# Turned values, weight splits and norm sums in another order, and an output that starts as a copy of x

## What was changed

In the GLA and HGRN2 branches the values of one head are turned, copied and signalled by themselves (`turned`, a bank of their own for the second head) instead of both heads together. Several `upto` and `weigh` calls and the bounds of the HGRN2 gate (`bounds`) stand elsewhere in the order of ScalarE and VectorE. For the closing norm the sum of 15 squared blocks is multiplied with ones between the two units of the last projection, the last squared block is added by a second matmul into the same bank, and a root of one column stands two blocks ahead of the end. Main memory's out_y is first written with x by a transfer from main memory to main memory; VectorE only scales the six parts, and GpSimd issues six transfers that add them to out_y.

```diff
--- before.py
+++ after.py
@@ -338,6 +338,12 @@
 
             return ((br0_hi, br0_lo), (br1_hi, br1_lo))[m % 2] if m < 4 else (br1_hi, br1_lo)
 
+        def turned(v):
+
+            if v == 0:
+                return ps[:, 2:4, 0:P], ps[0:3 * TS, 4, 0:P]
+            return ps[:, 7, 0:2 * P].rearrange("p (a c) -> p a c", a=2), ps[0:3 * TS, 7, 2 * P:3 * P]
+
         def heads_before(i, nv):
             return (i, i * 2) if nv == 2 else (i + 4, i + 8)
 
@@ -356,9 +362,6 @@
                     for half in range(2):
                         ks = slice(half * 8, half * 8 + 8)
                         sp.dma_start(mem[:, ks], t["mem"][:, ks]).then_inc(S(f"mem_landed{half}"), 16)
-            for n, (k, width) in enumerate(Y_PARTS):
-                sp.wait_ge(S("y_ready"), n + 1)
-                sp.dma_start(t["out_y"][:, k:k + width], acc[:, k:k + width]).then_inc(S("y_stored"), 16)
             sp.wait_ge(S("y_stored"), 16 * len(Y_PARTS))
 
         @block.gpsimd
@@ -592,8 +595,13 @@
 
 
             wait_block(pool, "glu", WT - 1)
-            load(x_res[:], t["x"], "res_landed")
+
+            load(t["out_y"], t["x"], "res_landed")
             pool.wait_ge(S("a_stored"), 16)
+            pool.wait_ge(S("res_landed"), 16)
+            for n, (k, width) in enumerate(Y_PARTS):
+                pool.wait_ge(S("y_ready"), n + 1)
+                pool.dma_start(t["out_y"][:, k:k + width], acc[:, k:k + width], accum_op=ALU.add).then_inc(S("y_stored"), 16)
 
         @block.scalar
         def _(act):
@@ -808,12 +816,12 @@
 
                 return w, wv
 
-            def split_values(i, nv, vals):
-                w, _ = heads_of(i, nv)
-                w("vt")
-                for tt in range(2):
-                    f(vals[2][:, tt], ps[:, 2 + tt, 0:nv * P], ACT.Copy, "g_vT")
-                f(vals[2][0:3 * TS, 2], ps[0:3 * TS, 4, 0:nv * P], ACT.Copy, "g_vT")
+            def split_values(i, nv, vals, v):
+                _, wv = heads_of(i, nv)
+                wv("vt", v + 1)
+                by_token, of_samples = turned(v)
+                f(vals[2][:, 0:2, v * P:(v + 1) * P], by_token, ACT.Copy, "g_vT")
+                f(vals[2][0:3 * TS, 2, v * P:(v + 1) * P], of_samples, ACT.Copy, "g_vT")
 
             def distances(i, nv):
                 w, _ = heads_of(i, nv)
@@ -855,13 +863,11 @@
 
 
             u0 = UNIT["cr", 0]
-            upto(u0 + 2)
+            upto(u0 + 4)
             act.wait_ge(S("g_params"), 48)
             wait_block(act, "cr", 0)
             act.wait_ge(S("tab_kept"), 128)
             f(g_r[:], ps[0:GLA_RANK, bank(("cr", 0)), 0:T], ACT.Copy, frees(("cr", 0)))
-            act.wait_ge(S("lb_shift"), 1)
-            f(g_lb[:, 2], g_lb[:, 1], ACT.Exp, "lb_exp")
             for i in range(4):
                 vals = c_values
                 u0 = UNIT["ck", i]
@@ -877,6 +883,9 @@
                 act.wait_ge(S("c_w"), i + 1)
                 f(g_t[:, 3], g_t[:, 1], ACT.Ln, "c_l1", bias=1.0)
                 upto(u0 + 4)
+                if i == 0:
+                    act.wait_ge(S("lb_shift"), 1)
+                    f(g_lb[:, 2], g_lb[:, 1], ACT.Exp, "lb_exp")
                 wait_block(act, "ck", i)
                 f(g_k[:], out_of(("ck", i)), ACT.Copy, frees(("ck", i)))
                 upto(u0 + 6)
@@ -889,7 +898,7 @@
                     act.activation(vals[1][:, v, 0:T], out_of(("cv", 2 * i + v)), ACT.Copy)
                     f(behind(vals[1][:, v]), twice(out_of(("cv", 2 * i + v))), ACT.Copy, frees(("cv", 2 * i + v)))
                     upto(u0 + 9 + 2 * v)
-                split_values(i, 2, vals)
+                split_values(i, 2, vals, 0)
                 upto(u0 + 12)
                 gate("D", 4 * i)
                 upto(u0 + 13)
@@ -897,6 +906,7 @@
                 upto(u0 + 14)
                 wait_block(act, "cg", 2 * i)
                 f(vals[3][:, 0], out_of(("cg", 2 * i)), ACT.Exp, "g_ge", scale=-1.0)
+                split_values(i, 2, vals, 1)
                 upto(u0 + 16)
                 wait_block(act, "cg", 2 * i + 1)
                 f(vals[3][:, 1], out_of(("cg", 2 * i + 1)), ACT.Exp, "g_ge", scale=-1.0)
@@ -951,7 +961,7 @@
                 distances(i, 1)
                 upto(u0 + 11)
                 gate("C", 2 * i)
-                split_values(i, 1, vals)
+                split_values(i, 1, vals, 0)
                 upto(u0 + 13)
                 wait_block(act, "hg", i)
                 f(vals[3][:, 0], out_of(("hg", i)), ACT.Exp, "g_ge", scale=-1.0)
@@ -1050,6 +1060,8 @@
 
             for n in range(KT):
                 upto(END["out", n] + 4)
+                if n == KT - 2:
+                    f(sd[:, 0:1], eps[:], ACT.Sqrt, "norm_sd")
                 wait_block(act, "out", n)
                 key = ("out", n)
                 if n >= 2:
@@ -1059,6 +1071,7 @@
                     act.wait_ge(S("o_lo"), KT)
                 f(acc[:, n], out_of(key), ACT.Copy, frees(key), scale=norm_cols[:, 1, n:n + 1])
             act.wait_ge(S("norm_summed"), 3)
+            act.wait_ge(S("norm_sd"), 4)
             f(sd[:], ps[:, 2, 0:T], ACT.Sqrt, "norm_sd", scale=1.0 / D_MODEL, bias=eps[:])
 
         @block.vector
@@ -1171,17 +1184,19 @@
             upto(9)
             for k in range(8, KT):
                 split_memory(k)
-            upto(END["ek", 0])
+            upto(END["ek", 0] + 1)
             gated(1)
             dve.wait_ge(S("a_square"), 1)
             sg(dve.reciprocal(st_den, st_den), "a_inverse")
 
-            def conv(i):
+            def conv(i, lows=()):
                 wait_taken(dve, "dx", i)
                 link(dve.tensor_copy(d_xs[:, :, 0:3], d_cbuf[:, i]))
                 xp, xs = xc[:, 0:SEQ], by_seq(xc)
                 for j in range(4):
                     w = d_cols[:, j, i:i + 1]
+                    if j in lows:
+                        upto(lows[j])
                     if j == 0:
                         bias = d_cols[:, 4, i:i + 1]
                         link(ts(xp, d_xp[:, 0:SEQ], w, bias, ALU.mult, ALU.add))
@@ -1286,8 +1301,9 @@
                     weigh("E", 2 * i - 1)
                 if i:
                     upto(END["bE", 2 * i])
-                    conv(i)
+                    conv(i, {2: END["bE", 2 * i] + 1} if i == 1 else ())
                 if i == 1:
+                    upto(END["bE", 2] + 2)
                     weigh("E", 2)
                 if i:
                     upto(before + 3)
@@ -1425,7 +1441,7 @@
                 if half:
                     wv("up", half)
                 else:
-                    w("vT", 3, 3)
+                    dve.wait_ge(S("g_vT"), 2 * (heads_before(i, nv)[1] + nv))
                     w("kT", 2, 2)
                     second, third = slice(TS, 2 * TS), slice(2 * TS, 3 * TS)
                     v, high = vals[2][second, 2], g_vm[second, 0:nv * P]
@@ -1465,16 +1481,19 @@
                     sg(low(lo[:, br, :], vals[4][:, v:v + 1], 1.0, hi[:, br, :]), "g_lo")
 
 
+            def bounds():
+
+                dve.wait_ge(S("lb_exp"), 1)
+                link(dve.reciprocal(g_lb[:, 3], g_lb[:, 2]))
+                link(mul(g_lb[:, 3], g_lb[:, 3], g_lb[:, 2]))
+                link(sub(g_lb[:, 0], g_lb[:, 3], g_lb[:, 3]))
+                link(ts(g_lb[:, 1], g_lb[:, 0], -1.0, 1.0, ALU.mult, ALU.add))
+
             weigh("E", 15)
+            upto(UNIT["cr", 0] + 4)
             dve.wait_ge(S("d_stored"), 32)
             dve.wait_ge(S("g_params"), 48)
             sg(sub(g_lb[:, 1], g_lb[:, 0], g_lb[:, 0]), "lb_shift")
-            upto(UNIT["cr", 0] + 3)
-            dve.wait_ge(S("lb_exp"), 1)
-            link(dve.reciprocal(g_lb[:, 3], g_lb[:, 2]))
-            link(mul(g_lb[:, 3], g_lb[:, 3], g_lb[:, 2]))
-            link(sub(g_lb[:, 0], g_lb[:, 3], g_lb[:, 3]))
-            link(ts(g_lb[:, 1], g_lb[:, 0], -1.0, 1.0, ALU.mult, ALU.add))
             for i in range(4):
                 vals = c_values
                 u0 = UNIT["ck", i]
@@ -1519,6 +1538,8 @@
                 upto(u0 + 23)
                 low_outputs(i, 2, vals, br0_hi, br0_lo)
                 weigh("D", 4 * i + 2)
+                if i == 0:
+                    bounds()
                 upto(u0 + 26)
 
 
@@ -1590,7 +1611,7 @@
                          in_pair.unsqueeze(1).unsqueeze(3).to_broadcast([P, 4, 2, 16])))
                 sg(stt(a_K[:, 0], diagonal, a_d[:, i:i + 1], a_K[:, 0], ALU.mult, ALU.add), "a_K")
 
-            def block_states(i):
+            def block_states(i, lows):
                 b = i % 2
                 dve.wait_ge(S(f"a_tab{b}"), 32 * (i // 2 + 1))
                 if i == 0:
@@ -1612,6 +1633,7 @@
                     row = a_m[:, k].rearrange("p n q -> p (n q)")
                     ins = dve.tensor_tensor_scan(row, decay, row, 0.0, ALU.mult, ALU.add)
                 link(ins)
+                upto(lows)
                 mul(a_t1[:], a_m[:], cos)
                 link(mul(a_t2[:], a_m[:], sin))
```

(57 more changed lines are left out.)

## The program it belongs to

```python
h = rmsnorm(x, norm_pre[l])
p = split_cols(h @ w_in[l])
...
oc, gs = gla_branch(p["c_q"], p["c_k"], p["c_v"], p["c_r"], ...)
od, lh, cb = rglru_branch(p["d_x"], ...)
...
pb = jnp.einsum("ntcw,cwd->ntcd", branches, w_branch[l])
gate = jax.nn.sigmoid(h @ w_merge[l]).reshape(n, t, N_BRANCH, D_MODEL)
merged = jnp.einsum("ntcd,ntcd->ntd", gate, pb)
x = x + rmsnorm(merged @ w_out[l], norm_post[l])
```

## Where the time went without the edit

| | |
|---|---|
| time, median of 3 | 1904.7 us (1902.25 to 1908.6) |
| the profiled execution's own time | 1904.32 us |
| its span in the profile | 1902.5 us |
| TensorE busy, matmul / weight load | 1863.3 us (98%) / 1816.2 us (95%) |
| VectorE busy | 1257.2 us (66%) |
| ScalarE busy | 908.7 us (48%) |
| GpSimd busy | 423.8 us (22%) |
| moved by DMA | 350.62 MB, mean 184 GB/s |

### One profiled run, no edit

How to read it: one execution, slowest core, us unless ns; L and a number is a source line. 1 busy time by engine, 2 the same in 40 slices (tenths; PEclk the granted TensorE clock), 3 DMA queues, 4 the chain that set the end, 5 groups by cost and what they waited for, 6 DMA issues and landing times.

```text
span 1902.5 us, 39138 instructions
## 1 busy us (share of the span) xinstructions
PE 1863.3 (98%) x16422; PEld 1816.2 (95%) x16422; DVE 1257.2 (66%) x2228; ACT 908.7 (48%) x1338; POOL 423.8 (22%) x712
## 2 busy tenths in 40 slices
PE   7999999999999999999999999999999999999996
PEld 6999999999999999999999999998999999999996
DVE  8555559877766667666788888885556555544544
ACT  7533335554544544545656556663333333433442
POOL 5677778678700000000000000001000000000000
PEclk9999999999999999999999999999999999999998
DMA  6877765555554454545444555556544544655542
GB/s 253 320 273 238 254 221 183 191 174 178 181 189 167 162 192 144 192 145 204 158 164 161 168 179 170 170 166 217 173 168 164 191 159 148 208 167 166 167 167 83
DMA packets 91664, 350.62 MB, mean 184 GB/s; under 512 B 11776, under 2 KB 12176, under 8 KB 87904
## 3 DMA queue, kind: packets, MB, share of 16 engines
q1 hardware_dynamic: 77040, 280.53, 43.9%
q0 software_dynamic: 11568, 47.50, 7.0%
q10 hardware_dynamic: 2880, 20.09, 2.8%
HBM read 321.15 MB, written 26.92 MB: 183 GB/s over the span
## 4 chain that ended last, share of the span: by engine, by line
PE 68%; POOL 17%; DMA 7%; DVE 4%; issue 3%; ACT 1%; SPq 0%; ACTq 0%; POOLq 0%; DVEq 0%
PE ps L1699 67%; POOL st_t L372 4%; POOL st_wide L372 3%; POOL w_scratch L369 2%; POOL st_w L372 2%; POOL st_tab L372 2%; DMA st_w<-in_a_c 1%; DMA w_scratch<-st_wide 1%; DMA st_w<-in_a_b 1%; DVE w_lo L1079 1%; DMA raw<-in_w 1%; POOL st_z L372 1%; DMA tab_scratch<-st_t 1%; POOL st_a L372 1%; DMA st_w<-in_a_h 1%
## 5 line engine op out<-in xcount | busy, mean ns | idle before, releaser
L1699 PE MATMUL ps<-h_hi,w_hi 128*128 128x288 f32 x2960 | 882.0, 299 | 10.5 <-ACT h_hi L603 3.9
L1079 DVE TENSOR_TENSOR w_lo<-raw,w_hi 128x1024 fp32r<-128x1024 f32 x522 | 654.7, 1266 | 333.7 <-ACT w_hi L603 330.6
L1699 PE MATMUL ps<-h_hi,w_lo 128*128 128x288 f32 x2960 | 871.6, 295 | 0.0
L1699 PE MATMUL ps<-h_lo,w_hi 128*128 128x288 f32 x2960 | 866.9, 295 | 0.0
L603 ACT ACTIVATE w_hi<-raw 128x1024 fp32r<-128x1024 f32 x522 | 548.2, 1057 | 513.7 <-PE ps L1699 475.5
L1699 PEld LDWEIGHTS ps<-h_hi,w_hi 128*128 128x128 f32 x2960 | 554.8, 188 | 19.4 <-issue 9.6
L1699 PEld LDWEIGHTS ps<-h_hi,w_lo 128*128 128x128 f32 x2960 | 555.7, 188 | 1.1
L1699 PEld LDWEIGHTS ps<-h_lo,w_hi 128*128 128x128 f32 x2960 | 556.2, 188 | 0.3 <-DVE h_lo L1079 0.2
L1699 PE MATMUL ps<-br_hi,w_hi 128*128 128x288 f32 x640 | 192.1, 300 | 0.0
L1699 PE MATMUL ps<-br_hi,w_lo 128*128 128x288 f32 x640 | 188.8, 295 | 0.0
L1699 PE MATMUL ps<-br_lo,w_hi 128*128 128x288 f32 x640 | 188.3, 294 | 0.0
(11 more groups left out here) (384 smaller groups left out, 2292.2 us busy)
## 6 DMA issues: line engine op xcount, KB each, us to landing
raw<-in_w SPq DMA_DIRECT2D x522, 512.0 KB, 3.9
w_scratch<-st_wide POOLq DMA_DIRECT2D x72, 128.0 KB, 3.3
a_w<-w_scratch POOLq DMA_DIRECT2D x8, 1152.0 KB, 7.7
acc<-in_kc ACTq DMA_DIRECT2D x4, 2048.0 KB, 9.3
vc<-in_vc ACTq DMA_DIRECT2D x4, 2048.0 KB, 10.0
c_S<-in_gla POOLq DMA_DIRECT2D x4, 1024.0 KB, 7.2
out_gla_s<-c_S POOLq DMA_DIRECT2D x4, 1024.0 KB, 5.1
h_S<-in_hgrn POOLq DMA_DIRECT2D x8, 512.0 KB, 4.0
```

Of the source, the lines that this page charges most:

```text
L1079: return dve.tensor_tensor(out, a, b, ALU.subtract)
L1699: return pe.matmul(out, a, b, start=start, stop=stop)
```

## Forecast, written ahead of the run

TensorE was taken to bound the kernel almost to the end; 1904.7 us less 5 for the orders and about 0 for the tail gave 1899.7 us, range 1891 to 1909 us.

## Timing with the edit

Run time stayed within half a per cent, down by 0.30%.

| | before | changed kernel |
|---|---|---|
| time, median of 18 | 1905.73 us | 1899.99 us (1899.17 to 1902.28) |
| ratio, 95% interval | | 0.9970 (0.9963 to 0.9977) |
| span of the profiled execution | 1902.5 us | 1898.6 us |
| TensorE busy, matmul / weight load | 1863.3 / 1816.2 us | 1861.3 / 1815.1 us |
| VectorE busy | 1257.2 us | 1246.3 us |

The kernel is 5.7 us faster by the medians; the spans of the two profiled executions differ by 3.9 us. The two lower rows tell that this is a difference of larger numbers: the first scaled part (the first product of the closing norm) begins 11.25 us earlier (1877.83 against 1889.08 us), and 7.4 us of that are given back between there and the end.

A forecast was written before the change was run, and what follows sets the result against it.

The forecast's parts named there:

- TensorE bounds the kernel, and an order is worth the waits it takes away: Almost to the end, weight loads 95% busy; a changed VectorE or ScalarE order gains only what it takes from TensorE's waits.
- I take 5 us off here, of at most about 9: TensorE's waits for half_out (3.2 us), copied GLA values (1.1 us) and low weight halves (5.5 us): new orders save 5 us.
- which is not touched: Start of the kernel: part of the 5.5 us of waits for low weight halves lies there and stays.
- The norm's chain gains 0.9 us: Closing norm: the square root's table load moved forward and most sums already multiplied save about 0.9 us.
- VectorE has its last product 5.8 us sooner behind the first: Tail: six additions of x leave VectorE, 5.8 us in all; the last product is ready near 1894.0 instead of 1900.4.
- Adding runs at half the rate of a plain store: Final stores: 2.36 MB take 5.6 us at 423 GB/s; adding at an estimated half rate takes 11.2 us.
- The tail gains nothing: Kernel end: adding data moves from about 1891 and lands near 1902.8 us, gaining about 0; at full rate 5.5 us.
- The copy of x in main memory costs nothing: It replaces a load of equal size and falls where DMA engines are half idle, so 0 us.
- The rival, adding at a quarter of the plain rate (1911 us): Tail: adding takes 22 us, exposed behind the last product; tail grows 11 us, time 1911 us; any slower outcome given 0.16.

## Looking back

### Why the prediction was right in its time, and wrong in two of its terms

The forecast was 1899.7 us and the time is 1899.99 us. That the two agree to 0.3 us is luck: two errors of about 6 us had opposite signs. The orders of work gained about 11 us where 5 us were reckoned, and the tail lost 5 to 6 us where it was to lose nothing.

**The main cause of the measured outcome** is that the new orders of work on VectorE and ScalarE, with the shorter norm, took about 11 us from the way to the first product of that norm, and that storing by addition gave about 6 us of them back. With the old way of storing put back alone, the changed kernel took 1894.18 us instead of 1899.99 us (ratio to the kernel before 0.9939); with the adding store alone put on the kernel before, the time grew by 0.35% (4.0 to 9.5 us). Of the 11 us, the order of VectorE's work at the first block of the S5 stage is the largest piece: with it alone undone, the changed kernel took 1904.27 us.

**TensorE bounds the kernel, and an order is worth the waits it takes away: right, but for the clock.** TensorE's waits for VectorE's gated projection in the S5 stage (3.2 us) and for the GLA values (1.1 us) vanished, and those for low weight halves fell from 5.5 to 1.5 us.

**"I take 5 us off here, of at most about 9": the term that was mis-sized, by about half.** The last matmul came 10.4 us earlier in the profile. The three waits fell by 8.3 us, where 5 us were reckoned. On top of that, a long wait cost more than its length, which the forecast left out: behind the wait of 3.2 us in the S5 stage the granted clock was 0.64 over a stretch of 4 us, and matmuls started 0.24 us apart instead of 0.13, another 1.5 us. With the order at that one place undone, the kernel took 4.3 us more, and both the wait (3.0 us) and the low clock (0.69) were back.

The forecast also held that a part of the waits for low weight halves lay in the start, "which is not touched". It is touched: VectorE splits one unit further before it applies the second gate of the E branch. The wait of 1.5 us in the first 60 us is gone, and four of five executions with the new orders were 1.6 us ahead at 55 us, the fifth 0.4 us. On the other side, one wait for a low half, 1.2 us at about 530 us, was missing from an execution with the old orders as well, so that part of the 10.4 us is not shown to be the change's.

**The norm's chain gains 0.9 us: right.** From the last square to the first product it took 4.63 us, and takes 3.78 us. The square root no longer waits for its table, and the last sum over 15 blocks is multiplied ahead.

**VectorE has its last product 5.8 us sooner behind the first: right.** Six products take 5.3 us, where products and additions took 11.3 us, so it is 6.0 us.

**Adding runs at half the rate of a plain store: right, or a little less than half.** The DMA engines were full and moved about 200 GB/s, where plain stores had 423 GB/s. With the same transfers made plain, the kernel took 1893.11 us, so adding costs 6.9 us. The data moved for about 13 us, where 11.2 us were reckoned, and began some 3.3 us behind the first product, where 2.8 us were: GpSimd needed 0.9 to 1.7 us to issue an adding transfer, and 0.53 us for a plain one. The Trainium skill, DMA: Bandwidth & Descriptors, "Rules for kernel authors", says that an accumulate reads its destination and writes it later; the halved rate fits a second stream of reading, though no view here shows those reads as such: the profile counts 321.15 MB read from main memory in both kernels.

**"The tail gains nothing": the step that failed.** It lost about 6.5 us in the profile: 7.4 us from the first product to the end, less 0.85 us in the norm. The forecast's sum ended at the landing of the last transfer, which it put at 1902.8 us (its own terms, 1891 and 11.2 us, give 1902.2 us). The landing came later behind the first product than that, 17.0 us instead of 14.6 us, as the adding moved slower and began later. And the span ends another 3.8 us behind the landing, where the kernel before took 0.4 us. The forecast had no term for that. It is the closing drain of GpSimd, the instruction with which it ends its program, which lasted 14.5 us from the last issue and ended 3.5 us behind the last landing. In the kernel before, the same drain of 14.3 us lay at 1648 us, hidden under the projections, because GpSimd's last transfer was the load of x. To issue the result's transfers from GpSimd moved it to the end. That this alone has a price was shown by one transfer of 4 KB, issued by GpSimd when the result was ready, in a kernel that stored in the old way: 5.5 us. The larger part of the loss is still the adding: the same six transfers made plain, from GpSimd and with the same drain at the end, took 13.8 us from the first product to the end, against 20.8 us adding and 13.4 us in the kernel before.

What the drain waits for inside stays open. Its end followed the landing by 3.4 to 3.7 us in six of the seven kernels, and by 5.6 us behind the 4 KB transfer. No other engine's drain was late: in the changed kernel SyncE's closing drain took 7 ns, and VectorE's the 5.3 us of its last six products.

**The copy of x in main memory costs nothing: right.** It ran from 1637 to 1648 us, and the changed kernel's matmuls were as far ahead of the kernel before after it as before it: 10.9 us at 1368 us and at 1835 us.

**The rival, adding at a quarter of the plain rate (1911 us), did not occur.** The data moved at about 200 GB/s, against 423 GB/s plain.

### What to carry to other kernels

Before a transfer at the end is moved to another engine, look at what that engine does after its last issue. Here GpSimd's closing drain cost nothing at 1648 us, and at the end it lasted 3.5 to 5.6 us behind the last landing. An addition that leaves VectorE for the DMA engines has to be paid in transfer time: here 6.0 us of VectorE work became 6.9 us of slower transfer, at the one place where nothing covers it, and the new orders with the old store are the faster kernel (1894.18 us). Reckon a long wait of TensorE with the slow matmuls that may stand behind it: 3.2 us of waiting cost 4.6 us. And when a forecast comes out to 0.3 us, still check its terms one by one.

### What the runs showed of the hardware

- The closing drain of GpSimd lasted 13.2 to 14.5 us behind transfers that took 10 to 11 us to land, and 7.3 to 7.6 us behind ones that took 1.7 to 4 us. A transfer of 4 KB issued by GpSimd at the end cost 5.5 us.
- An adding transfer took GpSimd 0.9 to 1.7 us to issue, a plain one of the same shape 0.53 to 0.57 us, and the six together moved at about 200 GB/s instead of 350 to 400 GB/s.
- Behind TensorE's wait of 3.2 us in the S5 stage matmuls started 0.24 us apart instead of 0.13 us (granted clock 0.64 over 4 us); in another execution with the same orders a wait of 2.6 us at that place left the granted clock at 1.00.
